# Making the low parts of the second norm's h on GpSimd from a shifted copy left by ScalarE

## The diff under test

ScalarE now does two passes for each half tile: it adds the shift in place in the ring, waits for that, and copies the result, rounded, to the high part. GpSimd subtracts the high part from the shifted ring and signals `h_lo_ready`. VectorE keeps `scale_half`, which from the third half tile on waits until GpSimd has made the low part two half tiles before, since the ring has two places.

```diff
--- before.py
+++ after.py
@@ -481,8 +481,17 @@
                 for k in range(7):
                     table(i, k)
             pool.sem_inc(table_ready, 1)
+
+            def lo_half(t, s):
+                pool.wait_ge(h_hi_ready, DT * (1 + s) + t + 1)
+                cols = half_cols(HALVES[s])
+                tt(hl[:, t, 1, cols], ring(t, cols), hl[:, t, 0, cols].bitcast(F32), ALU.subtract).then_inc(h_lo_ready, 1)
+            for t in range(DT):
+                lo_half(t, 0)
             pool.wait_ge(acc_ready, 2 * UNITS)
             pool.memset(u4[:], 0.0).then_inc(u4_clear, 1)
+            for t in range(DT):
+                lo_half(t, 1)
 
             pool.wait_ge(mv_ready, 1)
             st.step(tt(hrstd[0:OS], mv[0:OS, :, 1:2], epsm[0:OS, :, 0:1], ALU.add))
@@ -541,7 +550,8 @@
 
                 act.wait_ge(nt_ready, DT * (1 + s) + t + 1)
                 cols = half_cols(HALVES[s])
-                fn(hl[:, t, 0, cols], ring(t, cols), ACT.Identity, bias=mod[:, SH2 + t, 0:1]).then_inc(h_hi_ready, 1)
+                st.step(fn(ring(t, cols), ring(t, cols), ACT.Identity, bias=mod[:, SH2 + t, 0:1]))
+                copy(hl[:, t, 0, cols], ring(t, cols)).then_inc(h_hi_ready, 1)
 
             act.wait_ge(prm_in, 16)
             cs = prmv("c")
@@ -842,16 +852,10 @@
 
             def scale_half(t, s):
                 cols = half_cols(HALVES[s])
+                if DT * s + t >= 2:
+                    dve.wait_ge(h_lo_ready, DT * (1 + s) + t - 1)
                 stt(out=ring(t, cols), in0=x[:, t, cols], scalar=mod[:, SC2 + t, 0:1], in1=pn[:, s, cols.start % HALF:HALF],
                     op0=ALU.mult, op1=ALU.mult).then_inc(nt_ready, 1)
-                dve.wait_ge(nt_ready, DT * (1 + s) + t + 1)
-
-            def lo_half(t, s):
-                dve.wait_ge(h_hi_ready, DT * (1 + s) + t + 1)
-                cols = half_cols(HALVES[s])
-                stt(out=hl[:, t, 1, cols], in0=ring(t, cols), scalar=mod[:, SH2 + t, 0:1],
-                    in1=hl[:, t, 0, cols].bitcast(F32), op0=ALU.add, op1=ALU.subtract).then_inc(h_lo_ready, 1)
-                dve.wait_ge(h_lo_ready, DT * (1 + s) + t + 1)
 
             def scale_group(sc):
 
@@ -1049,11 +1053,9 @@
             dve.wait_ge(spread_ready, 2)
             scale_half(0, 0)
             scale_half(1, 0)
-            lo_half(0, 0)
             residual_half(DT - 1, 1)
             for t in range(2, DT):
                 scale_half(t, 0)
-                lo_half(t - 1, 0)
                 if t == 3:
                     sum_half(DT - 2, 1)
                     sum_half(DT - 1, 1)
@@ -1062,18 +1064,14 @@
                 if t == 6:
                     norm_factor(3, slice(0, 2))
             split_lo(PU + 1)
-            lo_half(DT - 1, 0)
             dve.wait_ge(spread_ready, 3)
             scale_half(0, 1)
             scale_group(SC2)
             scale_half(1, 1)
             shift_group(SH2)
-            lo_half(0, 1)
             lo_group(1)
             for t in range(2, DT):
                 scale_half(t, 1)
-                lo_half(t - 1, 1)
-            lo_half(DT - 1, 1)
             st.mark(v.tensor_copy(x[:, :, 0:GB], x_g[:]))
 
             dve.wait_ge(h_lo_ready, 3 * DT)
```

## The program it belongs to

```python
h = modulate(rmsnorm(x, norm_ffn1), sh1, sc1)
x = x + 0.5 * g1 * swiglu(h, ffn1_w_in, ffn1_w_out)
h = modulate(rmsnorm(x, norm_mix), sh2, sc2)          # the second norm
u, q, k, v, g = jnp.split(h @ w_in_mix, IN_SPLITS, axis=-1)
...                                                   # S5 scan, retention, output projection
x = x + g2 * (jnp.concatenate([s5_out, ret_out], axis=-1) @ w_out_mix)
h = modulate(rmsnorm(x, norm_ffn2), sh3, sc3)
x = x + 0.5 * g3 * swiglu(h, ffn2_w_in, ffn2_w_out)
```

## The kernel as it stood

| what | value |
|---|---|
| time, median of 3 (lowest to highest) | 690.26 us (688.79 to 694.23) |
| the profiled execution | 688.42 us, span of its slowest core 686.6 us |
| TensorE busy (share of the span) | 641.0 us (93%) |
| VectorE busy | 550.0 us (80%) |
| ScalarE busy | 250.7 us (37%) |
| GpSimd busy | 188.8 us (28%) |
| chain that ended last | TensorE 68%, VectorE 15%, DMA 11%, issue 3%, ScalarE 2% |

### Its profile

One profiled execution on the slowest core, in us unless ns is written; L12 is line 12 of the kernel. 1 busy time (PEld: TensorE's weight loads), 2 busy tenths in 40 slices (PEclk: granted clock), 3 DMA queues, 4 the chain that ended last, 5 costly groups with the idle time before them and its releaser, 6 DMA issues.

```text
span 686.6 us, 8179 instructions; the slowest of 8 cores (678.6 to 686.6 us)
## 1 busy us (share of the span) xinstructions
PE 641.0 (93%) x3068; PEld 484.5 (71%) x3068; DVE 550.0 (80%) x820; ACT 250.7 (37%) x300; POOL 188.8 (28%) x262
## 2 busy tenths in 40 slices
PE   4799999999999999999999899999995994999994
PEld 0127888888888788888888689777874972666663
DVE  0348989999689899999996665777799577998875
ACT  1346234313211131312233335451401615877662
POOL 0000003999999999990000000000000000000000
PEclk9899999999999999999999999999998897999997
DMA  8995585669455765655663221331644349999970
GB/s 248 330 333 178 187 250 177 222 208 284 152 200 217 274 233 195 241 187 194 236 217 136 85 85 62 122 124 62 215 182 138 114 130 316 323 340 341 342 259 19
DMA packets 20630, 140.03 MB, mean 204 GB/s; under 512 B 2544, under 2 KB 2800, under 8 KB 5488
## 3 DMA queue, kind: packets, MB, share of 16 engines
q1 hardware_dynamic: 20592, 139.52, 60.1%
HBM read 138.61 MB, written 0.90 MB: 203 GB/s over the span
## 4 chain that ended last, share of the span: by engine, by line
PE 68%; DVE 15%; DMA 11%; issue 3%; ACT 2%; SPq 1%; DVEq 0%; ACTq 0%
PE acc L1374 26%; PE acc L1379 13%; PE acc L1730 5%; PE acc L1532 4%; DVE pn L774 4%; DMA late<-in_ada_pe 4%; DMA late_eighth<-in_down 3%; DMA raw<-in_down 3%; PE acc L1733 2%; PE acc L1412 2%; PE pn L1730 2%; PE pn L1532 2%; DVE wlo L977 2%; DMA raw<-in_up 2%; PE acc L1477 2%
## 5 line engine op out<-in xcount | busy, mean ns | idle before, releaser
L774 DVE SCALAR_TENSOR_TENSOR pn<-ada,c_row 128x1024 f32<-128x1024 f32 x144 | 183.3, 1273 | 3.2
L1374 PE MATMUL acc<-hl,whi 128*128 128x512 f32 x672 | 164.3, 397 | 0.0
L1374 PEld LDWEIGHTS acc<-hl,whi 128*128 128x128 f32 x672 | 126.7, 189 | 30.7
L498 ACT ACTIVATE whi<-raw 128x2048 fp32r<-128x2048 f32 (+2 forms) x48 | 81.1, 1692 | 58.0 <-DMA raw<-in_down 39.4
L977 DVE TENSOR_TENSOR wlo<-raw,whi 128x2048 fp32r<-128x2048 f32 (+2 forms) x41 | 84.1, 2052 | 11.0 <-ACT whi L498 8.6
L1379 PE MATMUL acc<-hl,wlo 128*128 128x512 f32 x336 | 85.6, 397 | 0.0
L1374 PE MATMUL acc<-hid,whi 128*128 128x512 f32 x308 | 74.5, 397 | 0.8 <-ACT whi L498 0.8
L1379 PEld LDWEIGHTS acc<-hl,wlo 128*128 128x128 f32 x336 | 63.3, 188 | 15.4
L498 ACT ACTIVATE hid<-h 128x512 fp32r<-128x512 f32 x22 | 13.9, 633 | 154.1 <-DVE h L1001 154.1
L1374 PEld LDWEIGHTS acc<-hid,whi 128*128 128x128 f32 x308 | 58.0, 189 | 15.3 <-ACT whi L498 1.3
L1532 PE MATMUL acc<-whi,hl 128*128 128x512 f32 x128 | 40.7, 399 | 1.4 <-DVE prod L1111 0.6
(11 more groups left out here) (362 smaller groups left out, 1069.6 us busy)
## 6 DMA issues: line engine op xcount, KB each, us to landing
ada<-in_ada SPq DMA_DIRECT2D x36, 1024.0 KB, 6.2
raw<-in_up SPq DMA_DIRECT2D x30, 1024.0 KB, 8.5
raw<-in_down SPq DMA_DIRECT2D x16, 704.0 KB, 6.5
raw<-in_proj SPq DMA_DIRECT2D x8, 1024.0 KB, 4.9
late<-in_up SPq DMA_DIRECT2D x8, 1024.0 KB, 21.0
ada_pe<-in_ada_pe SPq DMA_DIRECT2D x4, 1024.0 KB, 12.4
late<-in_ada_pe SPq DMA_DIRECT2D x4, 1024.0 KB, 28.4
more<-in_up SPq DMA_DIRECT2D x4, 1024.0 KB, 16.7
```

The lines of the kernel that those rows point to most:

```text
L498: return fn(out, in_, ACT.Copy, scale=scale)
L774: ins = stt(out=junk, in0=ada[i % 2][:, k], scalar=1.0, in1=c_row[:, c], op0=ALU.mult, op1=ALU.mult, accum_out=mod[:, ADA_DVE[2 * i + k], ...
L1374: mm(bank(n), w_of(whi[c % HI], t), rhs[:, t, part], start=(t == 0 and part == 0), stop=False)
```

## Forecast, written ahead of the run

TensorE was taken to bound the kernel at 1.40 us per half tile; a ring loop of 1.5 us, with sum and split behind it, would delay the next projection by 3.4 us: 690.3 + 3.4 = 693.7 us, range 690.0 to 698.5.

## Timing with the edit

New time over old: 0.9971, so close to no change.

| | before | after |
|---|---|---|
| median of 20 runs | 690.31 us | 689.02 us |
| ratio to before, 95% interval | | 0.9971 (0.9957 to 0.9985) |
| span of the profiled core | 686.6 us | 686.5 us |

The change makes the kernel about 2.0 us faster (0.29% of 690.31; the interval is 1.0 to 3.0 us), where about 3.4 us slower was forecast. The ratio leaves out runs in which the cores of one die ran longer at a lower granted clock, so it isn't the quotient of the two medians. The two profiled spans alone show nothing of it, as cores of one run differ by up to 10 us; the stages have to be measured from one fixed instruction to another.

The account below looks back on a forecast made before the run.

Parts of the forecast that it names:

- That TensorE can hardly use VectorE's freed time: First projection: TensorE bounds at 1.40 us per half tile, so taking one 0.48 us operation off VectorE hardly helps.
- TensorE waits there for weight splits anyhow: First half of the first projection: the added latency matters little because TensorE already waits; about 0.7 us lost.
- GpSimd's subtraction at 1.2 us: Low part of each half tile: estimated at 1.2 us, from 1.17 to 1.72 us, since VectorE mostly waits here.
- one turn of the ring: Scaling, shift, copy, subtraction and four handovers: about 3.0 us for two half tiles, 1.5 each against TensorE's 1.40.
- the copy: ScalarE's second pass in the loop through the ring, taken like the shift at 0.5 us.
- four handovers: Signals between engines in the loop through the ring, about 0.08 us each.
- the chain of loop, sum and split: Last low part near 459 instead of 454.3 us, then sum nf (0.82) and low split (2.29), ending near 462.5 us.
- Where the splits end behind the last low part: Low split of the next weights on VectorE ends near 462.5 us; TensorE began that projection at 459.12 before: 3.4 us.
- That TensorE works without a gap behind it: After the next projection's start: TensorE has no idle time, so the whole 3.4 us delay reaches the kernel's end.
- The strongest way to the other side: Not slower if GpSimd takes under 0.8 us, low parts stay ahead and weight splits come earlier: about 689.5 us.

## Afterwards

### Why the prediction was wrong

**The main cause.** The kernel got faster because VectorE lost the eight operations of 0.48 us where it was the bound: in the first half of the norm, where its queue also holds the two parts of a weight split, two sums of squares and a residual. TensorE had waited there three times, for two low parts of h and for one weight split. From the first matmul of this projection to the start of its second half took 13.74 us before and 12.03 after, 1.7 us less. Against that stands 0.66 us of latency ahead of the first low part (0.80 to 1.46 us). The net is 1.0 us, the same on all eight cores. The eight operations taken out of the second half brought nothing. With only the first half on GpSimd the stage was just as short (24.64 us, as with the whole change) and the kernel stood at 0.9975 of before; with only the second half there it took 25.85 us against 25.68, and the kernel stood at 0.9994. With ScalarE's two passes kept and VectorE subtracting again, it took 25.87 us.

**That TensorE can hardly use VectorE's freed time: wrong.** It was read from the second half, where VectorE was ahead of TensorE and where indeed nothing was gained (11.15 us both times). In the first half of the kernel before, the chain of waits lay off TensorE, nearly all on VectorE, from 432 to 445 us. The prediction put these stalls down as given, "TensorE waits there for weight splits anyhow", and added 0.7 us. But those splits are VectorE's own work in its own queue: whatever is taken out ahead of them brings them forward, and two of the three waits were for low parts. The right sum was plus 0.66 for latency, minus 1.7 for stalls.

**GpSimd's subtraction at 1.2 us: the term that was mis-sized.** It took 0.72 us. With it one turn of the ring, the two buffers through which the half tiles pass, was 2.30 us for two half tiles, 1.15 for each, where 3.0 and 1.5 were forecast against TensorE's 1.40. Of the 0.7 us too much, GpSimd makes up 0.48, the copy 0.09 (0.41 in place of 0.5) and four handovers 0.13 (about 0.05 in place of 0.08 each). Most of the forecast delay hung on GpSimd's term: with each low part made twice, at about 1.45 us, the turn was 3.08 us, the stage grew to 31.7 us and the kernel to 1.0076 of before. Between these two points a line gives, for 1.2 us, a stage of about 24.6 + 7.06 x 0.47 / 0.73 = 29.2 us, 3.5 us over before. That is an estimate, and close to the prediction's 3.4 us, but partly by luck. The prediction had 0.7 of its 3.4 us up to the end of the first half. With each low part made twice, 3.35 of the 6.0 us over before were lost up to there. So the chain of loop, sum and split was right in form; the price of GpSimd and the place of the delay were not.

**Why that price was too high.** It came from GpSimd's table operations of the same 256 columns, read as means of groups, 1.17 and 1.72 us. The prediction did see that VectorE was busy beside them and took something off, but asked how busy VectorE would be, not what it reads. The single operations of the kernel before already show it. The group with the mean of 1.17 us holds four subtractions of 128x256: two of 1.60 us and two of 0.73 and 0.74. Two of them with what ran beside them (core 6):

```profile
263.69 1.47 DVE L774 SCALAR_TENSOR_TENSOR pn<-ada,c_row 128x1024 f32<-128x1024 f32 x1
264.14 1.60 POOL L469 TENSOR_TENSOR et<-u_o,k_o 128x256 f32<-128x256 f32 x1
```

```profile
227.94 0.73 DVE L1020 SCALAR_TENSOR_TENSOR x<-acc,mod,x 128x504 f32<-128x504 f32 x1
228.25 0.74 POOL L469 TENSOR_TENSOR et<-u_o,k_o 128x256 f32<-128x256 f32 x1
228.95 0.74 POOL L470 TENSOR_TENSOR et<-q_o,swp 128x256 f32<-128x256 f32 x1
```

Beside a product of two SBUF inputs the subtraction took 1.60 us; beside an operation that reads one input from PSUM (`acc`) it took 0.74, and the addition behind it, with VectorE idle, 0.74 as well. The extra multiplication on VectorE showed the same from the other side: 0.83 to 1.15 us beside GpSimd's subtraction when both its inputs lie in SBUF, 0.68 us when one lies in PSUM, and GpSimd's own 0.72 us in both cases. The scaling reads one input from PSUM, so it leaves GpSimd alone. The Trainium skill, "SBUF — State Buffer", section "Who interferes with whom", says it as a rule: an operation of VectorE with two SBUF inputs contends with one of GpSimd that reads SBUF, and one with at most one SBUF input, outside the two-port modes, does not. The trace agrees, with 1.60 against 0.74 us for GpSimd and 1.15 against 0.68 us for VectorE.

**Where the splits end behind the last low part.** The low split of the next weights was forecast to end 3.4 us after the time at which TensorE began with them before. Counted from the last matmul ahead of the norm it ended after 24.26 us, against 24.37 before, and TensorE needed it 0.4 us later. The order of the work was foreseen rightly; with a shorter loop it just fitted. It is a small reserve: with the extra multiplications on VectorE the stage was 0.87 us longer.

**That TensorE works without a gap behind it: wrong as said.** It stood idle for 6.1 us ahead of the products of keys and values, where it waits for VectorE, on all eight cores of the kernel before. Most of a delay reaches the end even so: with each low part made twice 6.0 us more of stage became about 5.2 us more in all.

**The strongest way to the other side came true.** The prediction named it: GpSimd under 0.8 us and the splits earlier in the first half, about 689.5 us, 0.8 us under before. The stage gave 1.0 us; the median was 689.02.

**The rest of the gain.** The stage explains 1.0 of about 2.0 us. Another 0.36 us comes from a stop of VectorE of 0.50 us behind the scan, on every core in both traces of before and in none of the changed kernels; why it went away is open, as its operations and waits there are the same, and only the instructions ahead of them differ. These two steady parts are 1.4 us, a ratio of 0.998, which lies within the measured interval (0.9957 to 0.9985). Some 0.5 us more may come from the 32 matmuls of keys and values, 6.2 us before and 5.7 after, which ran at a mean granted clock of 0.57 and 0.65 in their first 6 us on the profiled cores; they took 5.5 to 6.3 us in the variants, and single cores differ as much, so this part is luck and not the change's own merit. The Trainium skill, "TensorE: Matmul & The Clock Gate", Part 1, says that the number of matmuls at the lower clock at the start of a kernel differs from run to run. The spread of 5.5 to 6.3 us here, after idleness inside a kernel, is in line with that. The unchanged kernel measured again stood at 0.9993 (0.9976 to 1.0009), so differences of 0.1% in the whole time can't be told apart, while the stage lengths can.

### What to carry to other kernels

An engine whose queue holds several kinds of work delays all of them; where the chain of waits runs through that engine, an operation taken out of the queue ahead can be a gain, also when the operation itself is not the one waited for. Split a stage into the parts where different engines are ahead, and price each by itself. And take the price of a GpSimd operation from single rows where VectorE reads as it will read beside it, from PSUM or from two places in SBUF; the mean of a group can mix both.

### What the runs showed of the hardware

- GpSimd subtracted 128x248 float32 elements in 0.72 us and 128x256 in 0.74, with one input and the output in the layout for TensorE; VectorE took 0.42 us. Where such a subtraction met a weight split on VectorE of 1.22 us (two SBUF inputs) that had begun before it, it took 1.66 us. The kernel before has GpSimd's subtraction of plain float32 tiles of 128x256 at 0.74 us too, and at 1.60 beside a product of two SBUF inputs on VectorE.
- VectorE's multiplication of 128x512 took 0.68 us beside a running GpSimd operation with one input in PSUM, and up to 1.15 us with both in SBUF; GpSimd's subtraction, which had started first, kept its 0.72 us.
- VectorE stood still for 0.50 us between two operations without a wait on another engine, on all cores, and no longer did so once instructions ahead of it had changed.
